# A hybrid decoder layer on one core: TensorE's expert pairs and SyncE's weight ring as loops, and other pieces at both ends

## The chip, the core and the metric

The kernel runs on one core of a Trainium2 chip. Five engines work beside each other, each with its own instruction stream: TensorE (PE in the rows, its weight loads PEld), VectorE (DVE), ScalarE (ACT), GpSimd (POOL) and SyncE (SP), which here issues nearly all DMAs. They meet only at semaphores: an instruction waits until a counter has reached a value. The metric is the device time of one execution in microseconds, the median of several runs. All 16 DMA engines of the core serve all queues.

## The reference, cut to what matters

One decoder layer for 256 tokens of width 1024, all in float32. Three token mixers (a diagonal state-space layer, attention over a sliding window, attention into a memory) are merged by gates and projected; then comes a mixture of 32 experts, of which each token uses its best four:

```python
logits = (t @ w_router + b_router)
top_vals, top_idx = lax.top_k(logits, TOP_K)
comb = jnp.sum(jax.nn.one_hot(top_idx, N_EXPERTS) * softmax(top_vals)[..., None], axis=1)
for e in range(N_EXPERTS):
    hid = t @ w1[e] + b1[e]                      # 1024 -> 2048
    x_glu = jnp.minimum(hid[:, ::2], 7.0)
    x_lin = jnp.clip(hid[:, 1::2], -7.0, 7.0)
    act = x_glu * jax.nn.sigmoid(1.702 * x_glu) * (x_lin + 1.0)
    out = out + comb[:, e:e + 1] * (act @ w2[e] + b2[e])   # 1024 -> 1024
```

The experts' weights are 32 x 12 MiB, 384 MiB of the 453 MB that the kernel moves.

## The kernel before, in words

**Stages.** From 0 to about 345 us come the mixers, the projection and the router; the weights of these go through a ring of four slots. Then come the experts, two at a time: 16 pairs. For each expert at most 64 tokens are gathered by a matmul with a one-hot matrix, go through both weight matrices, and are scattered back into the output, which stays in PSUM. (Should an expert have more than 64 tokens, later passes under `If(most > SLOTS)` repeat the stage; their code stands in the program behind the first pass and is jumped over here.)

**Weights.** A first matrix is four units of 2 MiB (`W1_UNITS`), a second one two (`W2_UNITS`). Units go through a ring of 12 slots (`UNITS`); the first ten (`WHOLE`) are filled by one DMA, the other two, which lie in two places, by two. One turn of the ring is one pair. SyncE issues the DMAs of 192 units in the order `FEED`, each after a wait: `used` counts the units that TensorE has gone through (`y_full` stands in for the last unit of a second matrix). In the kernel before, Python writes out every one of these waits and DMAs, with constants.

**TensorE's pair.** `pair(i)` takes the first matrix of expert 2i, the second of 2i - 1, the first of 2i + 1, the second of 2i. Work on other stages is put between the steps k or r of a matrix: the scatter of an earlier expert (`scatter`, L1514), the transposes of activations (`act_transposes`, L1481), the transposes of the one-hot matrices (L1546), the gather of the next pair (`gather`, L1426). `first_matrix` (L1455, biases L1469) and `second_matrix` (L1498) wait for `landed` of each unit in `arrived`. All 16 pairs of the first pass are written out with constants; only the later passes loop with `pe.Fori`, and in those `act_transposes` puts a 128x128 transpose ahead, since its index is no Python number.

VectorE and ScalarE loop over the pairs 1 to 14 already (L2090 and L987 are the loops' own lines).

**The ends.** At the start x comes in two DMAs of 512 KB (L402), the weights of u, the first projection, in four pieces of 512 KB (L396, L399); TensorE transposes x (L1037) after `x_in`, VectorE and ScalarE copy the transposes to `hT`, and u's matmuls (L1077) begin when a piece is there. At the end the second matrix of expert 31 has the scatter of expert 30 between its steps (after r = 3); ScalarE copies the last result (L935) into `y_sb`, the buffer that this scatter has read, the last scatter follows, VectorE and ScalarE copy the output from PSUM (L2100, L1003), and SyncE issues the four stores (L528).

Of the kernel before, what the change touches and what calls it, by code (L numbers as in the profile page):

```python
# [109 lines left out]
for _m, _e in FEED:  # L110
    FIRST_UNIT[_m, _e] = sum(W1_UNITS if _f == 1 else W2_UNITS for _f, _ in FEED[:FEED.index((_m, _e))])
TOTAL_UNITS = EXPERTS * (W1_UNITS + W2_UNITS)


def hybrid_layer(nc, x, mem, positions, attn_norm_g, mem_norm_g, w_in, b_gate,
# [6 lines left out]
    with ctx:  # L122
# [3 lines left out]
        def sem(name):  # L126
            return ctx.enter_context(nc.semaphore(name))
# [164 lines left out]
        u_part_in = [sem(f"u_part_in{i}") for i in range(3)]  # L292
        x_in = [sem(f"x_in{t}") for t in range(TT)]
        mem_in, gprm_in, roots_ready = sem("mem_in"), sem("gprm_in"), sem("roots_ready")
# [68 lines left out]
        def _(sp):  # L363
# [146 lines left out]
            feed_half(UNITS, 1)  # L510
            for u in range(UNITS + 1, TOTAL_UNITS):
                if u == UNITS + W1_UNITS:
# [8 lines left out]
                feed(u)  # L521

            def store_outputs(p):

                for t in range(TT):
                    for n in range(2):
                        sp.wait_ge(out_ready_act if n else out_ready, p * TT + (t + 1))
                        sp.dma_start(out[P * t:P * t + P, 512 * n:512 * n + 512],  # L528
                                     out_sb[:, t, 512 * n:512 * n + 512]).then_inc(out_done, 16)

# [154 lines left out]
        def _(act):  # L685
# [41 lines left out]
            for t in range(TT):  # L727
                act.wait_ge(x_in[t], 16)
                if t:
                    act.wait_ge(sq_done, t)  # L730
                square(xres[:, t, :], t)
# [200 lines left out]

            def empty_y(e, c, b=YB):
                act.wait_ge(y_full, e + (c + 1))
                nc.scalar.copy(y_sb[:, :], ps[:, b, :]).then_inc(y_ready, 1)  # L935

# [7 lines left out]
            def moe(p, first_pass):  # L944
# [49 lines left out]
                empty_y(p * EXPERTS, EXPERTS - 1, H0)  # L994
# [20 lines left out]
        def _(pe):  # L1015
# [41 lines left out]
            for t in range(TT):  # L1057
                pe.wait_ge(x_in[t], 16)
                for h in range(2):
                    transposes(f"xT{t}{h}", [xres[:, t, P * k:P * k + P] for k in range(4 * h, 4 * h + 4)])  # L1060
                if t == 0:
                    pe.wait_ge(gprm_in, 16)
                    transposes("gparam", [gprm[:, :]])

            def first_products():
# [3 lines left out]
                for k in range(KD):  # L1069
                    if k == 6:  # L1070
                        wait_block("u")
                    elif k % 2 == 0:
                        pe.wait_ge(u_part_in[k // 2], 16)
                    for t in range(TT):
# [363 lines left out]

            def first_matrix(eg, par, wait_hid, between, expert=None):

# [4 lines left out]
                for k in range(KD):  # L1445
                    if k % 2 == 0 and expert is None:
                        pe.wait_ge(again[k // 2], (eg + (par + 1 - EXPERTS)) * 16)
# [12 lines left out]
                    if k % 2 == 1:  # L1460
                        ins.then_inc(w1_again_used if expert is None else used, 1)
                    if k in between:
# [22 lines left out]

            def second_matrix(eg, c, expert=None, between={}, src=actT, b=YB):
                pe.wait_ge(actT_ready, eg + (c + 1))
                for r in range(KD):
                    if r % 4 == 0 and expert is None:
                        pe.wait_ge(again[W1_UNITS + r // 4], (eg + (c + 1 - EXPERTS)) * 16)  # L1490
# [11 lines left out]
                    if r == 3:  # L1502
                        ins.then_inc(w2_again_used if expert is None else used, 1)
                    if r == KD - 1:
# [3 lines left out]

            def scatter(eg, par, c, final=False):

                pe.wait_ge(y_ready, eg + (c + 1))
                for t in range(TT):
                    for h in range(2):
                        ins = mm(acc[t][h], scT[SLOTS * h:SLOTS * h + SLOTS, par, P * t:P * t + P],  # L1514
                           y_sb[SLOTS * h:SLOTS * h + SLOTS, :], start=False, stop=False,
                           skip_group_check=True)
# [3 lines left out]
            def moe(p, first_pass):  # L1520
# [9 lines left out]

                def pair(i, first=False, last=False, expert=None):

# [36 lines left out]
                    if first:  # L1569
# [5 lines left out]
                        if first_pass:  # L1575
# [7 lines left out]
                    first_matrix(e, 0, True, {2: lambda: scatter(e, 0, -2),  # L1583
                                              4: lambda: act_transposes(e, 1, -1)}, x0)
                    second_matrix(e, -1, before)
# [3 lines left out]
                    first_matrix(e, 1, True, between, x1)  # L1589
# [543 lines left out]
```

## Time and profile before

| | |
|---|---|
| median of 3 runs | 1263.11 us (1263.05 to 1263.55) |
| the profiled execution | 1262.92 us, span 1261.2 us |
| granted TensorE clock | 0.999 |
| PE busy | 1229.6 us, 97% |
| DVE, ACT, POOL busy | 293.4, 226.8, 92.5 us |
| DMA | 453.15 MB, mean 359 GB/s |
| instruction packets of PE's queue | 58, 0.95 MB |

The span runs from the first to the last instruction; the time beside it holds what lies around. PE's busy time counts matmuls whose ends are modelled, so a PE that is called busy may still wait a little. A chain of waits goes back from the last instruction to what released each step. Where it goes through a DMA, the DMA was what came last.

### The profile page before, as it was taken

How to read it: one execution, taken by the hardware profiler on the slowest of the kernel's cores; microseconds unless marked ns; L12 is line 12 of the kernel's file. 1: busy time of each engine (PE TensorE's matmuls, PEld its weight loads, DVE VectorE, ACT ScalarE, POOL GpSimd, SP SyncE). 2: the span in 40 equal slices, each digit the busy share in tenths (PEclk: the TensorE clock that was granted, in tenths of full speed). 3: DMA queues.
4: the chain of work that ended last, by engine and by line, in shares of the span. 5: the costliest groups of instructions: out<-in, count | busy, mean ns of one | idle time of the engine just before them, and what ended most of it. 6: DMA issues, size and time to landing. Idle time of an engine off the chain costs nothing.

```text
span 1261.2 us, 16571 instructions
## 1 busy us (share of the span) xinstructions
PE 1229.6 (97%) x7067; PEld 577.0 (46%) x7067; DVE 293.4 (23%) x692; ACT 226.8 (18%) x429; POOL 92.5 (7%) x190
## 2 busy tenths in 40 slices
PE   9999999999999999999999999999999999899997
PEld 4447888887533334343333434333333324243422
DVE  5976126313211021010102101010211101010101
ACT  3315447500211111010111101011110101010101
POOL 1394800000200000000000000000000000000000
PEclk9999999999999999999999999999999999999999
DMA  9833428176899999999999999999999999999995
GB/s 294 277 135 85 153 60 300 67 272 249 354 415 419 429 425 428 426 427 426 428 425 427 425 428 426 425 428 423 429 425 427 426 426 427 426 427 427 426 426 204
DMA packets 67919, 453.15 MB, mean 359 GB/s; under 512 B 15862, under 2 KB 17992, under 8 KB 39048
## 3 DMA queue, kind: packets, MB, share of 16 engines
q1 hardware_dynamic: 67664, 452.05, 87.6%
q8 instruction: 58, 0.95, 0.3%
q14 instruction: 13, 0.11, 0.0%
q10 hardware_dynamic: 184, 0.04, 0.0%
HBM read 448.79 MB, written 1.05 MB: 357 GB/s over the span
## 4 chain that ended last, share of the span: by engine, by line
PE 77%; DMA 20%; ACT 1%; DVE 1%; SPq 0%; issue 0%; another core or an unknown queue 0%; DVEq 0%
PE ps L1455 28%; DMA arena<-in_w_mlp 20%; PE ps L1212 12%; PE ps L1498 11%; PE ps L1052 7%; PE ps L1514 4%; PE ps L1426 4%; PE ps L1295 2%; PE ps L1481 2%; PE ps L1469 2%; PE ps L1077 1%; PE ps L1037 1%; PE ps L1546 1%; DMA arena<-in_w_in 1%; PE ps L1199 0%; ACT arena L697 0%
## 5 line engine op out<-in xcount | busy, mean ns | idle before, releaser
L1455 PE MATMUL ps<-arena 128*64 128x512 f32 x1928 | 441.2, 597 | 14.7 <-DMA arena<-in_w_mlp 14.3
L1455 PEld LDWEIGHTS ps<-arena 128*64 128x64 f32 x1928 | 131.1, 136 | 266.0 <-issue 245.9
L1498 PE MATMUL ps<-arena 128*64 128x512 f32 x1016 | 230.1, 597 | 4.3 <-DMA arena<-in_w_mlp 4.2
L2045 DVE TENSOR_SCALAR arena<-ps 128x512 f32<-128x512 f32 x32 | 22.1, 691 | 744.7 <-PE ps L1469 744.7
L1212 PE MATMUL ps<-arena 128*128 128x256 f32 x704 | 155.4, 380 | 0.1
L1212 PEld LDWEIGHTS ps<-arena 128*128 128x128 f32 x704 | 132.6, 190 | 20.5 <-issue 3.0
L1498 PEld LDWEIGHTS ps<-arena 128*64 128x64 f32 x1016 | 68.4, 136 | 151.5 <-issue 140.3
L1052 PE MATMUL ps<-arena 128*128 128x512 f32 x192 | 82.9, 592 | 0.0
L1426 PEld LDWEIGHTS ps<-arena 128*128 128x128 f32 x480 | 55.8, 191 | 24.3 <-issue 24.3
L929 ACT ACTIVATE arena<-arena 128x512 f32<-128x512 f32 x32 | 37.5, 1172 | 150.0 <-DVE arena L2045 150.0
L1514 PE MATMUL ps<-sq,arena 64*128 64x512 f32 x256 | 63.6, 615 | 0.7 <-ACT sq L935 0.7
L925 ACT COPY arena<-ps 128x512 f32<-128x512 f32 x32 | 18.8, 587 | 239.0 <-PE ps L1481 239.0
L1426 PE MATMUL ps<-arena 128*128 128x128 f32 x480 | 61.6, 281 | 0.0
L1052 PEld LDWEIGHTS ps<-arena 128*128 128x128 f32 x192 | 36.3, 190 | 45.0 <-issue 45.0
L935 ACT COPY sq<-ps 128x512 f32<-128x512 f32 x32 | 18.8, 586 | 149.1 <-PE ps L1498 149.1
L1481 PEld LDWEIGHTS ps<-ident,arena 64*64 64x64 f32 x1024 | 32.3, 134 | 26.0 <-issue 26.0
L1514 PEld LDWEIGHTS ps<-sq,arena 64*128 64x128 f32 x256 | 22.0, 186 | 41.8 <-issue 40.2
L955 ACT COPY arena<-ps 128x512 f32<-128x512 f32 x16 | 9.4, 586 | 154.7 <-PE ps L1546 154.7
L920 ACT COPY arena<-ps 128x512 f32<-128x512 f32 x31 | 18.2, 586 | 104.2 <-PE ps L1426 99.8
L1481 PE MATMUL ps<-ident,arena 64*64 64x64 f32 x1024 | 36.7, 221 | 0.0
L2052 DVE TENSOR_TENSOR arena<-arena 128x512 f32<-128x512 f32 x32 | 35.1, 1096 | 1.1
L1469 PE MATMUL ps<-arena,bias_row 32*64 32x512 f32 x256 | 34.8, 613 | 0.0
(213 smaller groups left out, 736.2 us busy)
## 6 DMA issues: line engine op xcount, KB each, us to landing
arena<-in_w_mlp SPq DMA_DIRECT2D x159, 2048.0 KB, 38.6
arena<-in_w_mlp SPq DMA_DIRECT2D x50, 1024.0 KB, 35.1
arena<-in_w_in SPq DMA_DIRECT2D x10, 2048.0 KB, 8.3
xres<-in_w_mlp SPq DMA_DIRECT2D x16, 1024.0 KB, 38.3
arena<-in_w_mem_kv SPq DMA_DIRECT2D x2, 2048.0 KB, 12.6
arena<-in_w_br_swa SPq DMA_DIRECT2D x2, 2048.0 KB, 12.3
arena<-in_w_out SPq DMA_DIRECT2D x2, 2048.0 KB, 8.5
arena<-in_w_in SPq DMA_DIRECT2D x4, 512.0 KB, 7.7
```

What stands on the lines that cost most here:

```text
L929: nc.scalar.activation(act_sb.rearrange("p n (i c) -> p n i c", i=4), hid_g.rearrange("p n (c i) -> p n i c", i=4), ACT.Sigmoid, scale=ALP ...
L1052: ins = mm(o, lhs[:, k, P * t:P * t + P], w[:, k, :], start=(k == 0), stop=(k == KD - 1))
L1212: ins = mm(o[:, SEQ * c:SEQ * c + SEQ], w[:, k, P * ch:P * ch + P], rhs[:, k, :], start=(k == 0), stop=(k == kn - 1), skip_group_check=True)
L1295: ins = mm(o, merged[:, k, P * t:P * t + P], w[:, k, :], start=(k == 0), stop=(k == KD - 1))
L1426: ins = mm(ps[:, b, P * k:P * k + P], h2[:, t, P * (4 * n + k):P * (4 * n + k) + P], onehot[:, t, :], start=(t == 0), stop=(t == TT - 1), ...
L1455: ins = mm(ps[SLOTS * h:SLOTS * h + SLOTS, H0 + n, :], hgT[:, k, SLOTS * par:SLOTS * par + SLOTS], w[:, 512 * q:512 * q + 512], start=(k = ...
L1469: ins = mm(ps[SLOTS * h:SLOTS * h + SLOTS, H0 + n, :], bias_row[rows, par, :], b1_sb[rows, :], start=False, stop=True, skip_group_check=True)
L1481: ins = mm(ps[s, TB, col:col + SLOTS], act_sb[s, n, SLOTS * j:SLOTS * j + SLOTS], ident[s, s], start=(n == 0 and j == 0), stop=(n == 1 and ...
L1498: ins = mm(ps[SLOTS * o:SLOTS * o + SLOTS, b, :], src[:, r, :], w[:, 512 * o:512 * o + 512], start=(r == 0), stop=(r == KD - 1), skip_grou ...
L1514: ins = mm(acc[t][h], scT[SLOTS * h:SLOTS * h + SLOTS, par, P * t:P * t + P], y_sb[SLOTS * h:SLOTS * h + SLOTS, :], start=False, stop=Fals ...
L2045: V.tensor_scalar(hid_g, h[:, :, :, 0], LIMIT, None, ALU.min).then_inc(glu_in, 1)
L2052: V.tensor_tensor(a, hid_l.rearrange("p n (c i) -> p n i c", i=4), a, ALU.mult).then_inc(act_ready, 1)
```

## The change

TensorE writes out pair 0 and pair 15 alone. Pairs 1 to 7 and 8 to 14 are two loops (`pe.Fori`), whose waits for weights count by the loop's register (`arrived_in`). SyncE writes out the first two turns of the ring and the last; turns 2 to 14 are a loop (`turn`). The tables `TURN_OF`, `SECOND_ENDS` and `PAIR_AT` say which unit stands in which slot of a turn. Since the pair's index is a register there, `act_transposes` (unchanged) adds its 128x128 transpose.

At the ends: x comes in four DMAs of 256 KB with a semaphore each; u's weights come as k = 0, k = 1, k = 2 and 3, k = 4 to 7. In the last pair the transposes of the last activations stand after r = 3 instead of 4; the scatter of expert 30 comes after the whole second matrix of expert 31; ScalarE copies the last result into a buffer of its own (`y_last`); ScalarE issues the two stores of the output's right half.

```diff
+TURN_OF = ([(1, 0, 2), (1, 0, 3), (2, -1, 0), (2, -1, 1)] + [(1, 1, j) for j in range(4)]
+           + [(2, 0, 0), (2, 0, 1), (1, 2, 0), (1, 2, 1)])
+SECOND_ENDS = {3: 0, 9: 1}
+PAIR_AT = {(1, 0): 0, (2, -1): 4, (1, 1): 6, (2, 0): 10}
...
+        y_last = at(75, 512)
...
-                    for i in range(3):
-                        sp.dma_start(slot8[:, 2 * i:2 * i + 2, :], src[:, 2 * i:2 * i + 2, :])\
-                            .then_inc(u_part_in[i], 16)
-                    slot8, src = slot8[:, 6:8, :], src[:, 6:8, :]
+                    for i, ks in enumerate((slice(0, 1), slice(1, 2), slice(2, 4))):
+                        sp.dma_start(slot8[:, ks, :], src[:, ks, :]).then_inc(u_part_in[i], 16)
+                    slot8, src = slot8[:, 4:8, :], src[:, 4:8, :]
...
-                sp.dma_start(xres[:, t, :], x[P * t:P * t + P, :]).then_inc(x_in[t], 16)
+                for h in range(2):
+                    sp.dma_start(xres[:, t, 512 * h:512 * h + 512],
+                                 x[P * t:P * t + P, 512 * h:512 * h + 512]).then_inc(x_in[t][h], 16)
...
-            for u in range(UNITS + 1, TOTAL_UNITS):
+            for u in range(UNITS + 1, 2 * UNITS):
...
+            def turn(g, last=False):
+                for s in range(UNITS):
+                    if s in SECOND_ENDS:
+                        sp.wait_ge(y_full, g * 2 + (SECOND_ENDS[s] - 2))
+                    else:
+                        sp.wait_ge(used, g * 10 + (s - 8 - sum(1 for x in SECOND_ENDS if s > x)))
+                    m, de, j = (2, 1, s - WHOLE) if last and s >= WHOLE else TURN_OF[s]
+                    src = weights(m, g * 2 + de, j)
+                    if s < WHOLE:
+                        sp.dma_start(units[s], src).then_inc(landed[s], 16)
+                        continue
+                    for i in range(2):
+                        sp.dma_start(halves[s][i], src[:, 2048 * i:2048 * i + 2048])\
+                            .then_inc(last_landed if last and (s, i) == (UNITS - 1, 1) else landed[s], 16)
+            with sp.Fori(2, TURNS_OF_RING - 1) as g:
+                turn(g)
+            turn(TURNS_OF_RING - 1, last=True)
...
+                    act.wait_ge(out_ready_act, p * TT + (t + 1))
+                    act.dma_start(out[P * t:P * t + P, 512:D], out_sb[:, t, 512:D]).then_inc(out_done, 16)
...
+            def arrived_in(i, m, de, j):
+                u = WHOLE + PAIR_AT[m, de] + j
+                s, extra = u % UNITS, u // UNITS
+                if s >= WHOLE:
+                    pe.wait_ge(landed[s], i * 32 + 32 * extra)
+                else:
+                    pe.wait_ge(landed[s], i * 16 + 16 * (extra + (s == 0)))
+                return halves[s]
...
-                    second_matrix(e, 0, x0, {4: odd_transposes} if last else {2: lambda: next_gather(1)})
+                    second_matrix(e, 0, x0, {3: odd_transposes} if last else {2: lambda: next_gather(1)}, loop=loop)
...
-                    for i in range(EXPERTS // 2):
-                        pair(i, first=(i == 0), last=(i == EXPERTS // 2 - 1), expert=2 * i)
-                        if i == EXPERTS // 4:
-                            pe.wait_ge(count_ready, 1)
-                            most = pe.value_load(count[0:1, 0:1], min_val=0, max_val=SEQ)
+                    pair(0, first=True, expert=0)
+                    with pe.Fori(1, EXPERTS // 4) as i:
+                        pair(i, loop=i)
+                    pe.wait_ge(count_ready, 1)
+                    most = pe.value_load(count[0:1, 0:1], min_val=0, max_val=SEQ)
+                    with pe.Fori(EXPERTS // 4, EXPERTS // 2 - 1) as i:
+                        pair(i, loop=i)
+                    pair(EXPERTS // 2 - 1, last=True, expert=EXPERTS - 2)
...
-                second_matrix(eg0, EXPERTS - 1, EXPERTS - 1 if first_pass else None,
-                              {3: lambda: scatter(eg0, 0, EXPERTS - 2)}, actT_last, H0)
-                scatter(eg0, 1, EXPERTS - 1, final=True)
+                second_matrix(eg0, EXPERTS - 1, EXPERTS - 1 if first_pass else None, {}, actT_last, H0)
+                scatter(eg0, 0, EXPERTS - 2)
+                scatter(eg0, 1, EXPERTS - 1, True, y_last)
```

TensorE where one pair ends and the next begins, in the kernel before: the end of a second matrix (L1498), the next pair's first matrix (L1455), a scatter (L1514) and the transposes of activations (L1481).

```order
L1498 MATMUL ps<-arena 64x512 [waits landed9]
L1498 MATMUL ps<-arena 64x512 x7
L1455 MATMUL ps<-arena 64x512 [waits landed10,hid_free,gather_ready]
L1455 MATMUL ps<-arena 64x512 x7
...
L1514 MATMUL ps<-sq,arena 128x512 [waits y_ready]
...
L1481 MATMUL ps<-ident,arena 64x64 [waits act_ready]
L1481 MATMUL ps<-ident,arena 64x64 x15
```

The same place in the changed kernel (L1542 is the second matrix, L1497 the first, L1639 the loop, L1518 the transpose put ahead, L1523 those of the activations); the first two rows stand at the body's end, the others at its head.

```order
L1542 MATMUL ps<-arena 64x512 [waits landed9]
L1542 MATMUL ps<-arena 64x512 x7
L1639 REGISTER_ALU
L1639 COMPARE_AND_BRANCH
...
L1474 REGISTER_ALU [waits hid_free,gather_ready]
L1497 MATMUL ps<-arena 64x512 [waits landed10]
L1497 MATMUL ps<-arena 64x512 x7
...
L1558 MATMUL ps<-sq,arena 128x512 [waits y_ready]
...
L1518 MATMUL ps<-ident 128x128 [waits act_ready]
L1523 MATMUL ps<-ident,arena 64x64 x16
```

A branch stands between two matrices that followed each other directly, the waits of the pair's head are done at a register step, and one transpose more stands ahead of the sixteen.

TensorE at the very end, before: the last activations' transposes (L1481) stand inside the second matrix of expert 30, a scatter inside that of expert 31.

```order
L1498 MATMUL ps<-arena 64x512 [waits landed9]
L1498 MATMUL ps<-arena 64x512
L1481 MATMUL ps<-ident,arena 64x64 [waits act_ready,actT_ready]
...
L1498 MATMUL ps<-arena 64x512 x6
L1498 MATMUL ps<-arena 64x512 [waits landed10,actT_ready]
...
L1514 MATMUL ps<-sq,arena 128x512 [waits y_ready]
...
L1498 MATMUL ps<-arena 64x512 [waits landed11]
...
L1498 MATMUL ps<-xres,arena 64x512 [waits last_landed]
...
L1514 MATMUL ps<-sq,arena 128x512 [waits y_ready]
```

And now (L1523 the transposes, L1542 the second matrices, L1558 the scatters):

```order
L1523 MATMUL ps<-ident,arena 64x64 [waits act_ready,actT_ready]
...
L1542 MATMUL ps<-arena 64x512 [waits landed9]
...
L1542 MATMUL ps<-arena 64x512 [waits landed10,actT_ready]
...
L1542 MATMUL ps<-arena 64x512 [waits landed11]
...
L1542 MATMUL ps<-xres,arena 64x512 [waits last_landed]
...
L1558 MATMUL ps<-sq,arena 128x512 [waits y_ready]
...
L1558 MATMUL ps<-arena 128x512 [waits y_ready]
```

The transposes went ahead of the wait for `landed9`, the scatter of expert 30 behind the wait for `last_landed`, and the last scatter reads the new buffer.

## Rows read from the trace of the kernel before

**Rows 1.** The page's forty slices: DMA's busy share, and what it moved.

```profile
DMA  9833428176899999999999999999999999999995
GB/s 294 277 135 85 153 60 300 67 272 249 354 415 419 429 425 428 426 427 426 428 425 427 425 428 426 425 428 423 429 425 427 426 426 427 426 427 427 426 426 204
```

**Rows 2.** Stretches: length, PE, PEld, DVE, ACT, POOL busy (records), clock, DMA, GB/s.

```profile
400.00:900.00 500.00, 500.00 (x2936) 189.55 (x2933) 75.32 (x162) 58.09 (x81) 0.00 (x0) 1.00 1.01 426
900.00:1240.00 340.00, 321.11 (x1896) 118.80 (x1892) 46.95 (x94) 36.92 (x51) 0.00 (x0) 1.00 1.00 425
```

**Rows 3.** The chain of waits, 800 to 1000 us: start, duration, what.

```profile
815.67 0.59 PE ps L1546 x4
...
870.80 0.59 PE ps L1546 x4
...
928.34 0.59 PE ps L1546 x4
...
987.20 0.59 PE ps L1546 x4
```

**Rows 4.** The chain of waits, the last pair.

```profile
1224.22 0.59 PE ps L1546 x4
```

**Rows 5.** PE's waits after 900 us: total us, times, longest.

```profile
PE ps L1455 <- DMA arena<-in_w_mlp: 14.3, 12, 1.3
PE ps L1498 <- DMA arena<-in_w_mlp: 4.2, 7, 1.1
```

**Rows 6.** DMA queues, 400 to 900 us, PE's instructions: packets, MB, share of 16 engines.

```profile
q8 instruction: 24, 0.39, 0.3%
```

**Rows 7.** The same from 385 to 1170 us.

```profile
q8 instruction: 35, 0.57, 0.3%
```

**Rows 8.** Branches by line: times, ns least/median/most, first and last start us.

```profile
L1610 PEldq COMPARE_BRANCH  x1: 3347/3347/3347, 1252.9 to 1252.9; - x1
L2090 DVEq COMPARE_BRANCH  x14: 50/56/62, 444.0 to 1179.6; - x14
L987 ACTq COMPARE_BRANCH  x14: 40/45/54, 451.0 to 1186.6; - x14
```

**Rows 9.** Line L1434, 495 to 510 us, the next pair's wait; columns as in rows 8.

```profile
L1434 PEldq EVENT_SEMAPHORE  x1: 51/51/51, 501.5 to 501.5; - x1
```

**Rows 10.** Timeline of the weight loads there: start, us, engine, line, what.

```profile
505.41 0.14 PEld L1455 LDWEIGHTS ps<-arena 128*64 128x64 f32 x2 [0.28 <-issue]
```

**Rows 11.** DMA issues: number, KB each, median us to landing.

```profile
arena<-in_w_mlp SPq DMA_DIRECT2D x159, 2048.0 KB, 38.6
...
br_bc<-in_b_router SPq DMA_DIRECT2D x1, 16.0 KB, 7.5
```

**Rows 12.** Timeline of the head: start, us, engine, line, what.

```profile
0.80 0.87 SPq L402 DMA_DIRECT2D xres<-in_x  x2
...
6.47 1.29 DVE L1639 TENSOR_TENSOR arena<-ps,gT_all 128x512 f32<-128x512 f32 x2
...
8.30 3.70 PE L1077 MATMUL ps<-arena 128*128 128x512 f32 x8 [1.05 <-DMA arena<-in_w_in]
```

**Rows 13.** Timeline of the tail.

```profile
1236.38 1.11 DVE L2052 TENSOR_TENSOR arena<-arena 128x512 f32<-128x512 f32 x1
...
1238.10 1.08 PE L1498 MATMUL ps<-arena 128*64 128x512 f32 x4 [0.32 <-DMA arena<-in_w_mlp]
...
1239.11 1.15 PE L1481 MATMUL ps<-ident,arena 64*64 64x64 f32 x32
...
1252.91 1.99 PE L1514 MATMUL ps<-sq,arena 64*128 64x512 f32 x8 [0.69 <-ACT sq L935]
...
1254.79 1.82 SPq L528 DMA_DIRECT2D layer_out<-arena  x4
```

**Rows 14.** Stretches near the end; columns as in rows 2.

```profile
1248.00:1249.00 1.00, 1.00 (x6) 0.20 (x4) 0.00 (x0) 0.00 (x0) 0.00 (x0) 1.00 0.02 8
1249.00:1251.00 2.00, 2.00 (x12) 0.72 (x10) 0.00 (x0) 0.00 (x0) 0.00 (x0) 1.00 0.00 0
```

More of the change, by code:

```diff
@@ L112 @@
 TOTAL_UNITS = EXPERTS * (W1_UNITS + W2_UNITS)
+TURNS_OF_RING = TOTAL_UNITS // UNITS
+TURN_OF = ([(1, 0, 2), (1, 0, 3), (2, -1, 0), (2, -1, 1)] + [(1, 1, j) for j in range(4)]
+           + [(2, 0, 0), (2, 0, 1), (1, 2, 0), (1, 2, 1)])
+SECOND_ENDS = {3: 0, 9: 1}
+PAIR_AT = {(1, 0): 0, (2, -1): 4, (1, 1): 6, (2, 0): 10}
 def hybrid_layer(nc, x, mem, positions, attn_norm_g, mem_norm_g, w_in, b_gate,
@@ L292, in hybrid_layer @@
         u_part_in = [sem(f"u_part_in{i}") for i in range(3)]
-        x_in = [sem(f"x_in{t}") for t in range(TT)]
+        x_in = [[sem(f"x_in{t}{h}") for h in range(2)] for t in range(TT)]
         mem_in, gprm_in, roots_ready = sem("mem_in"), sem("gprm_in"), sem("roots_ready")
@@ L521, in _ @@
                 feed(u)
+            def turn(g, last=False):
[15 more added lines that the diff above has]
+            turn(TURNS_OF_RING - 1, last=True)
             def store_outputs(p):
                 for t in range(TT):
[L526 to L529, printed above, removed]
+                    sp.wait_ge(out_ready, p * TT + (t + 1))
+                    sp.dma_start(out[P * t:P * t + P, 0:512], out_sb[:, t, 0:512]).then_inc(out_done, 16)
             sp.wait_ge(count_ready, 1)
@@ L727, in _ @@
             for t in range(TT):
-                act.wait_ge(x_in[t], 16)
+                for h in range(2):
+                    act.wait_ge(x_in[t][h], 16)
                 if t:
@@ L931, in sigmoid, with empty_y @@
                                      scale=ALPHA).then_inc(sig_done, 1)
-            def empty_y(e, c, b=YB):
+            def empty_y(e, c, b=YB, y=y_sb):
                 act.wait_ge(y_full, e + (c + 1))
-                nc.scalar.copy(y_sb[:, :], ps[:, b, :]).then_inc(y_ready, 1)
+                nc.scalar.copy(y[:, :], ps[:, b, :]).then_inc(y_ready, 1)
             def first_quarters():
@@ L993, in moe @@
                     most = act.value_load(count[0:1, 0:1], min_val=0, max_val=SEQ)
-                empty_y(p * EXPERTS, EXPERTS - 1, H0)
+                empty_y(p * EXPERTS, EXPERTS - 1, H0, y_last)
                 return most
@@ L1057, in _ @@
             for t in range(TT):
-                pe.wait_ge(x_in[t], 16)
                 for h in range(2):
+                    pe.wait_ge(x_in[t][h], 16)
                     transposes(f"xT{t}{h}", [xres[:, t, P * k:P * k + P] for k in range(4 * h, 4 * h + 4)])
@@ L1069, in first_products @@
                 for k in range(KD):
-                    if k == 6:
+                    if k == 4:
                         wait_block("u")
-                    elif k % 2 == 0:
-                        pe.wait_ge(u_part_in[k // 2], 16)
+                    elif k < 3:
+                        pe.wait_ge(u_part_in[k], 16)
                     for t in range(TT):
@@ L1437, in arrived, with first_matrix @@
                 return halves[u % UNITS]
-            def first_matrix(eg, par, wait_hid, between, expert=None):
+            def arrived_in(i, m, de, j):
[6 more added lines that the diff above has]
+                return halves[s]
+            def first_matrix(eg, par, wait_hid, between, expert=None, loop=None):
                 if wait_hid:
@@ L1445, in first_matrix @@
                 for k in range(KD):
-                    if k % 2 == 0 and expert is None:
+                    if k % 2 == 0 and loop is not None:
+                        unit = arrived_in(loop, 1, par, k // 2)
+                    elif k % 2 == 0 and expert is None:
                         pe.wait_ge(again[k // 2], (eg + (par + 1 - EXPERTS)) * 16)
@@ L1460, in first_matrix @@
                     if k % 2 == 1:
-                        ins.then_inc(w1_again_used if expert is None else used, 1)
+                        ins.then_inc(w1_again_used if expert is None and loop is None else used, 1)
                     if k in between:
@@ L1484, in act_transposes, with second_matrix @@
                 ins.then_inc(actT_full, 1)
-            def second_matrix(eg, c, expert=None, between={}, src=actT, b=YB):
+            def second_matrix(eg, c, expert=None, between={}, src=actT, b=YB, loop=None):
                 pe.wait_ge(actT_ready, eg + (c + 1))
                 for r in range(KD):
-                    if r % 4 == 0 and expert is None:
+                    if r % 4 == 0 and loop is not None:
+                        unit = arrived_in(loop, 2, c, r // 4)
+                    elif r % 4 == 0 and expert is None:
                         pe.wait_ge(again[W1_UNITS + r // 4], (eg + (c + 1 - EXPERTS)) * 16)
@@ L1502, in second_matrix @@
                     if r == 3:
-                        ins.then_inc(w2_again_used if expert is None else used, 1)
+                        ins.then_inc(w2_again_used if expert is None and loop is None else used, 1)
                     if r == KD - 1:
@@ L1507, in second_matrix, with scatter @@
                         between[r]()
-            def scatter(eg, par, c, final=False):
+            def scatter(eg, par, c, final=False, y=y_sb):
                 pe.wait_ge(y_ready, eg + (c + 1))
@@ L1514, in scatter @@
                         ins = mm(acc[t][h], scT[SLOTS * h:SLOTS * h + SLOTS, par, P * t:P * t + P],
-                           y_sb[SLOTS * h:SLOTS * h + SLOTS, :], start=False, stop=False,
+                           y[SLOTS * h:SLOTS * h + SLOTS, :], start=False, stop=False,
                            skip_group_check=True)
@@ L1529, in moe, with pair @@
                     gather(p * 16, 1, YB)
-                def pair(i, first=False, last=False, expert=None):
+                def pair(i, first=False, last=False, expert=None, loop=None):
                     e = 2 * i
@@ L1583, in pair @@
                     first_matrix(e, 0, True, {2: lambda: scatter(e, 0, -2),
-                                              4: lambda: act_transposes(e, 1, -1)}, x0)
-                    second_matrix(e, -1, before)
+                                              4: lambda: act_transposes(e, 1, -1)}, x0, loop)
+                    second_matrix(e, -1, before, loop=loop)
                     between = {2: lambda: scatter(e, 1, -1), 3: slot_transposes, 6: even_transposes}
@@ L1588, in pair @@
                         between[4] = lambda: next_gather(0)
-                    first_matrix(e, 1, True, between, x1)
-                    second_matrix(e, 0, x0, {4: odd_transposes} if last else {2: lambda: next_gather(1)})
+                    first_matrix(e, 1, True, between, x1, loop)
+                    second_matrix(e, 0, x0, {3: odd_transposes} if last else {2: lambda: next_gather(1)}, loop=loop)
                 most = None
                 if first_pass:
-                    for i in range(EXPERTS // 2):
-                        pair(i, first=(i == 0), last=(i == EXPERTS // 2 - 1), expert=2 * i)
-                        if i == EXPERTS // 4:
-                            pe.wait_ge(count_ready, 1)
-                            most = pe.value_load(count[0:1, 0:1], min_val=0, max_val=SEQ)
+                    pair(0, first=True, expert=0)
[6 more added lines that the diff above has]
+                    pair(EXPERTS // 2 - 1, last=True, expert=EXPERTS - 2)
                 else:
```

## The prediction

> **What bounds the kernel now.** I read the page's slices first. From the tenth of forty slices on, DMA stands at nine tenths or more and moves about 426 GB/s [rows 1], while PE is called 97% busy. Two full engines cannot both be the bound, so I cut the expert stage in two [rows 2]: from 400 to 900 us PE is busy for all 500 us, from 900 to 1240 us for 321 of 340, and DMA runs at the same rate in both. The reader is to see that PE loses something after 900 us and DMA nothing anywhere.
>
> The chain of waits says what. One pair of experts is one period of the four transposes of L1546. Between 815.67 and 870.80 us the period is 55.13 us, PE work back to back; between 928.34 and 987.20 us it is 58.86 us [rows 3]. A pair needs 24 MiB of weights, and 25.17 MB at 426 GB/s are 59.1 us. So PE enters the stage behind a stock of landed weights, gains 3.7 to 4 us a pair on the DMA, has used up the stock by about 900 us, and then goes at the DMA's pace. The list of waits agrees: PE's waits for weights (14.3 and 4.2 us) all lie after 900 us [rows 5]. The end is therefore set by when the last weights land, plus a fixed tail.
>
> What PE can lose without moving the end follows: from 870.80 us six periods of 55.13 us would have brought it to 1201.6 us, and it was there at 1224.22 us [rows 4]. That is 22.6 us, or 1.6 us for each of the 14 pairs that the change puts into loops.
>
> **The change part by part.**
>
> *TensorE's loops.* Two loops of seven iterations: 12 taken back edges, two entries that fall through. Each iteration adds two 128x128 transposes ahead of those of the activations; four of that kind take 0.59 us [rows 3], so 28 of them cost 28 x 0.147 = 4.1 us of PE. Below zero they can't go, and at the longest record of such a shape would still stay under 9 us. The register steps and the waits that stand alone run on the sequencer, which is ahead of the array: the wait that opens the next pair was done at 501.5 us, its first matmul began at 505.41 us [rows 9, 10], a lead of 3.9 us. Behind such a wait stand only matmuls of the same pair, whose operands it guards anyway.
>
> What the back edge costs decides the rest. A taken branch of DVE's loop takes 0.05 to 0.06 us; PE's one taken branch, at the very end, over the code of the later passes, took 3.347 us [rows 8]. DVE's loop holds 18 engine records a turn (162 in the 500 us from 400 to 900), PE's body some 650 (5,869 in the same stretch) [rows 2], and 35 instruction packets were fetched from 385 to 1170 us [rows 7], 2.5 a pair. I take PE's back edge to behave as its long jump, not as DVE's short one: the page it goes back to is not kept. The bounds are 0.05 us and, under a busy DMA, 7.5 us (the landing time of a 16 KB load that was issued into a busy queue [rows 11]; the long jump was made when the queues were empty). I take 5.0 us, nearer to the row of the same operation. Of that 3.9 us lie under the sequencer's lead, 1.1 us shows: 12 x 1.1 = 13.2 us. With the transposes PE loses 17.3 us, less than the 22.6 us it has: 0 at the end. Were that cover gone, all 17.3 us would count.
>
> The rule that speaks against this edit stands in the Trainium skill, Runtime: NRT & Kernel Launch, section "Instruction fetch mechanics": a sequencer prefetches straight on, and a taken branch to a page outside its window waits for that page. The 3.347 us row agrees; no run shown here has a loop that spans pages. By the rule the sum is the one I make here; without it, it is the first rival's.
>
> *Instruction traffic.* 24 instruction packets, 0.39 MB, took 0.3% of 16 engines over 500 us [rows 6]: 24 us of one engine, 1.0 us a packet, or 1.5 us of the whole DMA for 24. If pages are fetched anew each time round, a loop of 2.5 to 2.7 pages touches 3 or 4 and one ahead: 4 to 5 packets instead of 2.5, so some 26 more in 14 pairs. By bytes that is 26 x 16.4 KB at 426 GB/s = 1.0 us, by engine time 26 x 1.0 / 16 = 1.6 us. It falls on the bound: I take +1.0 us (if nothing is fetched anew, about 30 packets go: -1.2 to -1.9 us).
>
> *SyncE's loop.* The same transfers in the same order with the same counts; a wait, a register step or two and an issue for each. A transfer lands 38.6 us after its issue [rows 11], at 4.9 us each some eight deep, so a few tenths of a microsecond of register work and a branch of some 0.06 us (or one page fetch each turn) are hidden by that queue: 0, and no gain below. If PE runs later, slots come free later; its 17.3 us are less than half of the 38.6.
>
> *The head.* x comes in four pieces, u's first weights in pieces of 256 KB. PE begins u at 8.30 us, when the first 512 KB of the weights land; its inputs come from DVE's two copies, the first done at 7.1 us, the second at 7.76 us [rows 12]. 256 KB less at some 0.39 MB/us is 0.65 us earlier, 7.65 us, when the first matmul of each k has its copy and the second's is due: I take -0.6. The two issues more on SyncE (0.43 us each [rows 12]) lie beside transfers that are still running; if not, the head gives +0.3. From there to the experts the chain is PE work, so the weights' stream starts 0.6 us earlier too.
>
> *The tail.* The last weights trickle in until 1249 us: 8 GB/s are left in the microsecond before it [rows 14]. Before, PE put the scatter of the last but one expert ahead of them and then waited 0.69 us for ScalarE's copy [rows 13]. After: the transposes (1.08 us) go ahead of the weights that landed at 1238.1, their activations being ready at 1237.5; r = 4 to 7 end at 1242.6, the first half of the last expert at 1246.6, and its last two steps still wait for 1249.0 us. They end at 1250.9, the postponed scatter at 1252.8, under which ScalarE copies into its own buffer, and the last scatter starts at 1252.8 instead of 1252.91: 0.1 us, since the saved wait is taken back by the landing. The four stores were issued one after another by SyncE over 1.82 us [rows 13]; with two on ScalarE's queue the last starts some 0.3 us earlier. Together -0.4 us (bounds +0.2, and -1.0 if the landing weren't late).
>
> **The sum.** The profiled execution took 1262.92 us, its span 1261.2. 1262.92 - 0.6 - 0.4 + 1.0 + 0 = 1262.9 us; the median of the runs shown is 0.2 us higher, so 1263.0 us.
>
> **The rivals.**
>
> *The loops stay in the instruction memory.* Then the back edge costs 0.06 us and PE fetches nothing for 14 pairs. For it: DVE's and ScalarE's loops branch in 0.04 to 0.06 us. Against it: those bodies are a fraction of a page, and before, PE fetched a packet for each 245 records (5,869 in 24 packets [rows 2, 6]), as if only room just left behind were refilled. -1.2 to -1.9 us in place of +1.0: 1263.1 - 1.0 - 1.5 = 1260.6 us.
>
> *The back edge is not covered (slower).* Place: the sequencer at the end of each pair. From a stall of 3.9 + (22.6 - 4.1) / 12 = 5.4 us on, PE becomes the bound and each further tenth costs 1.2 us. For it: the fetch has to pass engines that are full, where at 1252.9 us they were empty. At 6.2 us: 12 x 2.3 + 4.1 - 22.6 = 9.1 us, 1272 us; at 7.5 us it would be 25 us. Against it: an instruction packet under load took 1.0 us of an engine, hardly more than its data takes, so it doesn't stand long in line.
>
> *The ends give more than I count,* -3.5 us, with the landing at the end moving ahead by some 2.5 us: 1260.6 us. For it, only half of the engines' time is used in the last 10 us; against it, nothing in the change spreads those packets.
>
> **How the numbers follow.** Within 0.2% (2.5 us) this kernel's time can't be told from no change. Forecast 0.48, resident loops 0.20, uncovered back edge 0.28, larger ends 0.04. The forecast's own range is 1261.0 to 1264.5 us. Faster takes half of the resident case, some of the larger ends and a small edge of the forecast: 0.16. Slower takes nearly all of the uncovered case and a little of the forecast: 0.28. The range reaches down to the resident case with its better figure and up to a stall of 6.3 us: 1259.8 to 1273.0.
>
> **What would show it.** The forecast: the stretch from 400 to 1240 us still at 426 GB/s; PE's period between 56 and 57 us early on and 59 later; PE's waits for weights fallen from 18.8 us to a few, not gone; some 60 instruction packets of PE's queue in the looped pairs instead of 35; PE's compare-and-branch near 5 us, 12 times. Resident loops: branches under 0.1 us and at most a dozen packets. Uncovered: no PE wait for weights left, DMA under nine tenths late, a period over 59 us. The head: u beginning at 7.7 us. The tail: the last scatter at 1252.8 and the last store's issue by 1255.9 us. I am wrong in the main if DMA is no longer full from 400 us on while PE's work per pair is unchanged.

## The result, and the profile after

The changed kernel took 1257.29 us (median of five runs, 1256.53 to 1258.14), the kernel before, beside it on the same chip, 1263.22 us (1263.05 to 1264.26): a ratio of 0.9949, 95% interval 0.9938 to 0.9959. I had forecast no change, 1263.0 us, in a range that began at 1259.8 us. The profiled execution took 1257.29 us, its span 1255.6 us instead of 1261.2 us.

What I took for the open question, the back edge of TensorE's loop, is answered by the branches (times, ns least/median/most, first and last start in us, as in [rows 8]):

```profile
L1639 PEldq COMPARE_BRANCH  x7: 76/208/233, 448.4 to 782.3; - x7
L1643 PEldq COMPARE_BRANCH  x7: 76/207/223, 837.9 to 1177.4; - x7
L1657 PEldq COMPARE_BRANCH  x1: 3682/3682/3682, 1246.7 to 1246.7; - x1
```

A branch that falls through takes 0.08 us, one that goes back 0.21 us, and only the jump over the code of the later passes still takes microseconds. TensorE's instruction queue from 385 to 1170 us, against 35 packets in [rows 7]:

```profile
q8 instruction: 5, 0.08, 0.0%
```

The loops stay in the instruction memory: three packets come when the first loop is first gone through (406 to 446 us), two at the second's first turn (802 and 826 us), and none in the turns behind. The pace of a pair is read from the four 128x128 transposes that stand once in it (L1590 after, L1546 in [rows 3]):

```profile
876.52 0.66 PE L1590 MATMUL ps<-ident,arena 128*128 128x128 f32 x4
932.17 0.66 PE L1590 MATMUL ps<-ident,arena 128*128 128x128 f32 x4
987.82 0.66 PE L1590 MATMUL ps<-ident,arena 128*128 128x128 f32 x4
```

The period is 55.65 us instead of 55.13. The two transposes that were added are the whole of the difference: from the start of one to the start of what follows it are 0.26 us. The timeline of the changed kernel has it:

```profile
828.88 0.33 PE L1518 MATMUL ps<-ident 128*128 128x128 f32 x1
829.14 1.15 PE L1523 MATMUL ps<-ident,arena 64*64 64x64 f32 x32
```

The branch doesn't show in the array's work. From the last steps of the second matrix ahead of the loop's end to the next first matrix the chain of waits has 4.44 us before and 4.45 us after (first before, then after):

```profile
832.36 4.44 PE ps L1498 x20
836.80 5.15 PE ps L1455 x24
```

```profile
837.88 4.44 PE ps L1542 x20
842.33 5.15 PE ps L1497 x24
```

So TensorE does 7.3 us more in 14 pairs, and yet the kernel ends earlier. The stretches of [rows 2] now:

```profile
400.00:900.00 500.00, 500.00 (x2934) 190.61 (x2932) 75.17 (x162) 58.05 (x81) 0.00 (x0) 1.00 1.01 427
900.00:1240.00 340.00, 331.37 (x1952) 123.84 (x1950) 46.96 (x94) 38.12 (x53) 0.00 (x0) 1.00 1.01 427
```

The rates are 1 and 2 GB/s above those before. That is the size of the rounding, but 0.3% of 840 us would already be 2.5 us, so these two rows decide nothing. What can be read is the very end. First the kernel before, then the changed one; the last three columns are clock, mean share of the 16 DMA engines and GB/s:

```profile
1241.00:1244.00 3.00, 2.91 (x16) 0.88 (x14) 0.00 (x0) 0.59 (x1) 0.00 (x0) 1.00 0.49 202
1244.00:1246.00 2.00, 2.00 (x12) 0.81 (x10) 0.00 (x0) 0.00 (x0) 0.00 (x0) 1.00 0.50 205
1246.00:1248.00 2.00, 2.00 (x10) 0.69 (x8) 0.00 (x0) 0.00 (x0) 0.00 (x0) 1.00 0.13 53
```

```profile
1241.00:1244.00 3.00, 3.00 (x16) 1.17 (x14) 0.00 (x0) 0.00 (x0) 0.00 (x0) 1.00 0.18 76
1244.00:1246.00 2.00, 2.00 (x12) 0.58 (x8) 0.00 (x0) 0.00 (x0) 0.00 (x0) 1.00 0.00 0
```

Before, one half of the engines had finished by 1241 us and the other half worked on until after 1246 us, with the last bytes after 1248 us [rows 14]. After, the engines finish nearly together, and the last bytes move before 1243 us. The last count of the last weights' semaphore comes at 1243.7 us instead of 1249.0 us: 5.3 us of the span's 5.6 us. The same shows in the median time from a 2 MB issue to its landing, which is the arrival of the slowest engine's part: 38.6 us in [rows 11], now

```profile
arena<-in_w_mlp SPq DMA_DIRECT2D x159, 2048.0 KB, 32.5
```

The trace holds 16 counts of a unit's semaphore for each 2 MB transfer; I read them as one for each engine, counted when its part has landed. Below are the times in us after the first of the 16, for one unit early in the expert stage, one in its middle and one near its end (named by the time of the last count). The last number is the unit's spread; how far an engine's count comes behind the first is its lag.

```
before,  437 us: 0.0 0.1 0.1 0.1 0.2 0.2 0.3 0.4 0.5 0.6 1.0 1.4 2.2 2.4 2.8 3.3
before,  793 us: 0.0 0.1 0.2 0.2 0.3 0.4 0.7 1.3 3.1 3.2 3.7 4.0 5.2 5.5 5.9 6.4
before, 1214 us: 0.0 0.1 0.2 0.2 0.3 0.4 0.7 1.3 6.7 7.8 7.8 8.3 8.5 8.6 9.1 9.5
after,   437 us: 0.0 0.1 0.3 0.4 0.5 0.7 0.7 0.7 0.8 0.9 1.1 1.2 1.3 1.6 1.7 1.8
after,   796 us: 0.0 0.2 0.4 0.5 0.6 0.8 0.8 0.9 0.9 1.1 1.3 1.5 1.6 1.8 1.9 2.5
after,  1214 us: 0.0 0.3 0.5 0.7 0.8 0.9 1.1 1.7 1.8 2.0 2.0 2.2 2.4 2.5 2.6 2.9
```

Before, eight engines stay together and the other eight fall back step by step, to 9.5 us: the last count stands at 4.9 us for the unit that landed at 704 us, at 6.4 us for that of 744, at 7.9 us for that of 903, at 9.5 us for that of 1101. From the first line to the third the sixteen lags together grow by 53.9 us, and 35 of TensorE's packets fell in that time: 1.5 us for each. After, the spread almost stands still. All engines are full from 400 us on, and an engine that has lost a microsecond doesn't win it back.

The tail after (timeline: start, us, engine, line, what):

```profile
1238.92 5.37 PE L1542 MATMUL ps<-arena 128*64 128x512 f32 x24 [1.25 <-DMA arena<-in_w_mlp]
1244.10 1.91 PE L1542 MATMUL ps<-xres,arena 128*64 128x512 f32 x8
...
1247.76 1.88 PE L1558 MATMUL ps<-arena 64*128 64x512 f32 x8
...
1249.54 1.20 SPq L556 DMA_DIRECT2D layer_out<-arena  x2
...
1250.52 0.36 ACTq L1033 DMA_DIRECT2D layer_out<-arena  x1
```

The last scatter starts 5.15 us earlier than in [rows 13] (1252.91), and from there to the end of the span it is 7.84 us instead of 8.29: together the 5.6 us.

### The profile page after: what moved, and what is told of

Its sections match the earlier page's. It is cut to its first block, busy times and chain, and to the rows that moved or that the text cites. A ratio compares the mean times of both kernels' runs of the same rounds, so it can differ in the third digit from the quotient of the medians.

```text
span 1255.6 us, 17307 instructions
## 1 busy us (share of the span) xinstructions
PE 1236.1 (98%) x7095; PEld 583.5 (46%) x7095; DVE 293.3 (23%) x692; ACT 226.7 (18%) x429; POOL 92.7 (7%) x190
## 4 chain that ended last, share of the span: by engine, by line
PE 84%; DMA 8%; SPq 5%; ACT 1%; DVE 1%; issue 1%; POOL 1%; ACTq 0%; DVEq 0%; POOLq 0%
PE ps L1497 31%; PE ps L1542 15%; PE ps L1242 10%; DMA arena<-in_w_mlp 7%; PE ps L1082 7%; PE ps L1456 4%; PE ps L1558 4%; PE ps L1523 2%; PE ps L1325 2%; PE ps L1511 2%; SPq L542 2%; SPq L545 2%; SPq L447 2%; PE ps L1107 1%; PE ps L1590 1%; PE ps L1067 1%
## 5 line engine op out<-in xcount | busy, mean ns | idle before, releaser
L1497 PE MATMUL ps<-arena 128*64 128x512 f32 x1928 | 440.1, 597 | 6.9 <-DMA arena<-in_w_mlp 6.9
L1497 PEld LDWEIGHTS ps<-arena 128*64 128x64 f32 x1928 | 131.2, 137 | 256.4 <-issue 245.5
L1542 PE MATMUL ps<-arena 128*64 128x512 f32 x1016 | 229.0, 597 | 1.8 <-DMA arena<-in_w_mlp 1.6
L1542 PEld LDWEIGHTS ps<-arena 128*64 128x64 f32 x1016 | 68.8, 136 | 147.7 <-issue 143.2
L1558 PE MATMUL ps<-sq,arena 64*128 64x512 f32 x248 | 61.6, 615 | 0.0
L1558 PEld LDWEIGHTS ps<-sq,arena 64*128 64x128 f32 x248 | 21.3, 186 | 39.8 <-issue 39.8
L1523 PE MATMUL ps<-ident,arena 64*64 64x64 f32 x1024 | 36.7, 221 | 0.0
L1523 PEld LDWEIGHTS ps<-ident,arena 64*64 64x64 f32 x1024 | 32.4, 134 | 6.6 <-issue 3.2
```

Of the source, the lines that this page charges most:

```text
L1497: ins = mm(ps[SLOTS * h:SLOTS * h + SLOTS, H0 + n, :], hgT[:, k, SLOTS * par:SLOTS * par + SLOTS], w[:, 512 * q:512 * q + 512], start=(k = ...
L1523: ins = mm(ps[s, TB, col:col + SLOTS], act_sb[s, n, SLOTS * j:SLOTS * j + SLOTS], ident[s, s], start=(n == 0 and j == 0), stop=(n == 1 and ...
L1542: ins = mm(ps[SLOTS * o:SLOTS * o + SLOTS, b, :], src[:, r, :], w[:, 512 * o:512 * o + 512], start=(r == 0), stop=(r == KD - 1), skip_grou ...
```

## The experiments

Theory A: TensorE's instruction packets fell on one half of the DMA engines, and the slowest engine sets when the last weights land; the resident loops (those that stay in the instruction memory) took the packets away. Rivals: B, the ends of the change; C, SyncE's loop; D, TensorE's slower pace or the place of its waits.

**One part of the change at a time.** Four kernels, from the diff's parts:

```
e1_ends     x, u, scatter order, stores as after;  PE and SP written out as before
e2_loops    PE and SP loops;                       head and tail as before
e3_pe_loop  PE loops;                              all else as before
e4_sp_loop  SP loop;                               all else as before
```

> Only the ends of the change (x in four pieces, u's first weights in 256 KB pieces, the scatter of the last but one expert after the last weights, two stores on ScalarE's queue); TensorE's pairs and SyncE's ring are written out as before. Theory A (TensorE's 30 instruction packets fell on one half of the DMA engines and made the last weights land late): about 1263 us, between 1262.2 and 1263.3, 35 packets on TensorE's instruction queue between 385 and 1170 us, and a last landing near 1249 us. Rival B (the ends make the gain): 1257 to 1258 us. Rival C (SyncE's loop makes it): as A.

> Both loops, with the head and the tail of the kernel before. Theory A: 1257.5 to 1258 us, 5 packets on TensorE's instruction queue between 385 and 1170 us, last landing near 1243.7 us. Rival B: 1263 us, and a landing near 1249 us. Rival C: as A.

> TensorE's loops alone; SyncE's ring written out, head and tail as before. Theory A: 1257.5 to 1258.5 us (SyncE's own packets, two or three, stay). Rival C (SyncE's loop makes the gain): 1263 us, with a landing near 1249 us even though TensorE fetches only 5 packets. Rival B: 1263 us.

> SyncE's loop alone; TensorE's pairs written out, head and tail as before. Theory A: 1262.5 to 1263.3 us with 35 packets and a landing near 1249 us. Rival C: 1257.5 us. Rival B: 1263 us.

Measured, against 1263.83 us for the kernel before: e1 1262.76 us (ratio 0.9992, 0.9983 to 1.0001), e2 1257.91 us (0.9949, 0.9936 to 0.9963), e3 1257.94 us (0.9953, 0.9939 to 0.9967), e4 1263.73 us (0.9996, 0.9987 to 1.0005). TensorE's loops alone make the gain; B and C fall. e1 is 1.1 us below the kernel before, but its interval includes no difference, so whether the ends give something is open. The same stretch near the end, first in e4, then in e3, goes with the packets (36 and 5 from 385 to 1170 us):

```profile
1241.00:1244.00 3.00, 3.00 (x44) 1.62 (x42) 0.00 (x0) 0.59 (x1) 0.00 (x0) 1.00 0.51 213
```

```profile
1241.00:1244.00 3.00, 3.00 (x14) 0.98 (x15) 0.00 (x0) 0.00 (x0) 0.00 (x0) 1.00 0.01 3
```

**Half of the loops.** TensorE's second loop is written out, the first kept:

```diff
-                    with pe.Fori(EXPERTS // 4, EXPERTS // 2 - 1) as i:
-                        pair(i, loop=i)
+                    for i in range(EXPERTS // 4, EXPERTS // 2 - 1):
+                        pair(i, expert=2 * i)
```

> The changed kernel with the second of TensorE's loops (seven pairs) written out and the first kept. Theory A: half of the packets come back, some 17 of 35 to 40, and half of the lag: 1259.5 to 1260.5 us, the DMA engines' spread growing only in the second half. A rival by which having no loop at the end or any loop at all decides: 1263 us or 1257.3 us.

1259.93 us, ratio 0.9973 (0.9963 to 0.9982), with this from 385 to 1170 us:

```profile
q8 instruction: 21, 0.34, 0.2%
```

16 packets more than after, and nearly half of the gain of 5.9 us gone (1259.93 - 1257.29 = 2.6 us). The unit that landed at 797 us was spread over 2.4 us, the one at 1214 us over 7.0 us: the lag grows only while packets come.

**Is it the packets, or TensorE's pace?** The changed kernel with more work for TensorE and no more packets:

```diff
                 if not isinstance(eg, int):
-                    nc.tensor.transpose(ps[:, TB, 0:P], ident[:, :], ident[:, :])
+                    for _ in range(2):
+                        nc.tensor.transpose(ps[:, TB, 0:P], ident[:, :], ident[:, :])
```

> The changed kernel with one more 128x128 transpose at each of the 28 places in the loops: 28 x 0.15 us = 4.1 us more of TensorE's work and no packet more. TensorE waits 8.5 us for weights in the changed kernel; if these are slack, the time stays at 1257.3 us and the waits fall to some 4 us. If TensorE's pace sets the end in any part, up to 1261.4 us. By rival D, where a slower pace keeps the DMA engines in step, no loss or a small gain.

1257.66 us, ratio 0.9958 (0.9941 to 0.9975): no change. TensorE's waits for weights (us in total, times, longest), first after, then here:

```profile
PE ps L1497 <- DMA arena<-in_w_mlp: 6.9, 6, 1.3
...
PE ps L1542 <- DMA arena<-in_w_mlp: 1.6, 2, 1.3
```

```profile
PE ps L1497 <- DMA arena<-in_w_mlp: 4.1, 4, 1.3
PE ps L1543 <- DMA arena<-in_w_mlp: 1.8, 2, 1.1
```

They fell from 8.5 to 5.9 us. What was added is less than the 4.1 us that I expected: the period of a pair is 55.87 us (934.15 - 878.28, from L1591's transposes) instead of 55.65, or 3.1 us in 14 pairs. So most of it was taken from the waits, and nothing of it is seen at the end: TensorE has slack, and a slower pace by itself gives nothing. The rest of D falls with e5 and e9 below, where TensorE's loops and their waits stay as they are and an engine falls back all the same.

**Packets from an engine that does nothing else.** GpSimd is idle in the expert stage. Behind its last work it executes waits that have long been met, once written out and once in a loop (two of the waits below make one instruction):

```diff
+            for _ in range(160 * 128):            # e5; e9: 80 * 128
+                pool.wait_ge(consts, 1)
```

```diff
+            with pool.Fori(0, 160) as i:          # e6; e10: 0, 80
+                for _ in range(128):
+                    pool.wait_ge(consts, 1)
```

> The changed kernel, and on GpSimd, which is idle in the expert stage, 10,240 more instructions written out behind its last work: waits on a semaphore that has long had its value. They touch no data; they only have to be fetched, some 80 packets of 8 KB. Theory A (instruction packets delay the DMA engine that they fall on): the packets of this queue took 0.3 to 0.6 us each with empty engines; 80 of them on 8 engines put these 3 to 6 us behind, so the last weights land as late again and the time is 1260 to 1263 us; if they fall on all 16 engines alike, 1.5 to 3 us and no skew, 1259 to 1260 us. Rival D (TensorE's slower pace in the loops or the place of its waits keeps the engines in step, not the packets): 1257.3 us plus the bytes, 0.66 MB at 427 GB/s or 1.5 us at most, spread evenly, with a landing at 1243.7 to 1245 us.

> The control to the run beside it: the same 10,240 waits on GpSimd, but as 160 turns of a loop of 64, so that they are executed and hardly fetched. Theory A and rival D: 1257.3 us, last landing near 1243.7 us, and a packet or two on GpSimd's instruction queue in the expert stage. If executing them costs by itself (semaphore traffic), it shows here: over 1258.5 us.

e5 took 1307.48 us, ratio 1.0355 (1.0338 to 1.0372), far more than either theory had it. Its instruction queues from 385 to 1170 us:

```profile
q14 instruction: 69, 0.57, 0.2%
q8 instruction: 5, 0.08, 0.0%
```

All of GpSimd's packets hit one engine: of the unit that landed at 845 us, fifteen parts came within 3.5 us and one 27.7 us after the first. Theory A had the mechanism, but "on 8 engines" was carried over from TensorE's packets and was wrong for GpSimd's. Near the end 15 engines are done and one works on:

```profile
1280.00:1290.00 10.00, 9.66 (x72) 3.79 (x70) 1.37 (x2) 1.32 (x3) 0.00 (x0) 1.00 0.06 25
```

0.06 is one sixteenth, and 25 GB/s is about a sixteenth of 427. The loss, 50.2 us over after, is some 0.63 us for each of 80 packets, though the record of one shows 0.31 us. Some 0.65 MB of instructions cost 4% of a kernel that moves 452 MB.

The control e6 took 1264.63 us (1.0012, 1.0002 to 1.0022), which neither theory had foreseen, and doesn't settle it: its waits, at 90 ns each, outlasted the rest of the kernel,

```profile
L711 POOLq EVENT_SEMAPHORE  x10240: 17/43/43, 341.7 to 1262.3; - x197
```

while its last store was issued at 1249.73 us. So the pair was run again with half as many:

> The changed kernel with half as many waits written out on GpSimd: 5,120, or 40 packets of 8 KB. With twice as many, 79 packets all fell on one and the same DMA engine, and the time rose by 50.2 us, 0.64 us a packet. Theory A in this form (one engine's own stream of weights is what ends last, and each packet delays it by 0.64 us): 1257.3 + 40 x 0.64 = 1283 us, the spread of the landings growing to 23 to 26 us by 800 us and standing still from there. Rival E (the loss comes from the ring running dry once the lag passes its depth of some 32 us, so half the lag costs much less): 1258 to 1265 us.

> The control to the run beside it: the same 5,120 waits as 80 turns of a loop of 64. The loop of 160 turns ran until 1262.3 us, 88 ns a wait, and by itself set the end of that run; this one is over by some 800 us. Theory A: 1257.3 us and a last landing near 1243 us. If executing waits by itself disturbs the DMA engines: over 1259 us.

e9: 1278.87 us, ratio 1.0123 (1.0108 to 1.0139). e10: 1256.64 us, ratio 0.9951 (0.9936 to 0.9967), the time of the changed kernel, with the same waits executed. E, the ring running dry, falls as the source of the loss: half of the packets cost 21.6 us. That is 0.54 us for each, less than I had carried over, but the lag grows alike in both runs: by 19.1 us over 29 packets in e9 (units of 465 and 798 us), by 20.9 us over 33 in e5 (units of 470 and 845 us), or 0.66 and 0.63 us a packet. What reaches the end is the lag of the last unit, 24.6 us in e9, less the 3.5 us that the changed kernel has there anyway: 21.1 us. In e5 the lag stops at 30 to 32 us from about 900 us on. There the other engines lose time too (the DMA share from 900 to 1000 us is 0.97, not 1.01), as if they waited for free slots of the ring, which was not tested. In e9 the spread is 24.1 us at 798 us and 24.8 us at 1216 us, in e10 2.4 and 2.5 us. The end of e9, from the queue of packets to the one engine that is left:

```profile
q14 instruction: 37, 0.30, 0.1%
```

```profile
1240.00:1250.00 10.00, 10.00 (x76) 3.75 (x72) 0.00 (x0) 1.17 (x2) 0.00 (x0) 1.00 0.20 86
1250.00:1260.00 10.00, 9.81 (x76) 3.34 (x72) 3.10 (x4) 1.90 (x3) 0.00 (x0) 1.00 0.07 27
```

**The head.** The changed kernel with x and u's weights in the pieces of before (the lines for u and for the waits are left out here):

```diff
-                for h in range(2):
-                    sp.dma_start(xres[:, t, 512 * h:512 * h + 512],
-                                 x[P * t:P * t + P, 512 * h:512 * h + 512]).then_inc(x_in[t][h], 16)
+                sp.dma_start(xres[:, t, :], x[P * t:P * t + P, :]).then_inc(x_in[t], 16)
...
```

> The changed kernel with the head of the kernel before (x in two pieces, the first three quarters of u's weights in three pieces of 512 KB); loops and tail stay. My step on the head (u begins 0.6 us earlier and the whole chain with it): 1257.9 us. As the two traces read (u begins 0.2 us earlier, and the same work at 254 and 309 us is not earlier): 1257.0 to 1257.5 us, no difference.

1256.48 us, ratio 0.9946 (0.9932 to 0.9959): not slower than the changed kernel. The head of the change gives nothing. None of the kernels tried is faster than the changed one by more than can be measured.

## Why the prediction was wrong, step by step

- **The bound** was right: from 400 us on the DMA stream and a nearly fixed tail set the end, and TensorE's time doesn't. e8 shows it, and so do the last counts of the weights: in every run but e6 the span ends 11.9 to 13.2 us behind them, at 1243.7 us after, at 1265.2 us in e9 and at 1291.5 us in e5. What the step left open is which of the 16 engines comes last.
- **The transposes** cost nothing at the end, as I had it, but were sized too small: 0.147 us came from four in a row, and one that stands alone takes 0.26 us, so the 28 are 7.3 us and not 4.1.
- **The back edge** is the first step that failed. "The page it goes back to is not kept": it is. I took 5.0 us and it is 0.21 us. The rule that I weighed (Trainium skill, Runtime: NRT & Kernel Launch, "Instruction fetch mechanics": a taken branch out of a window of two pages waits for the fetch) doesn't hold for this loop, whose turn has 653 records in 55.65 us (5,866 in 500 us), or 2.7 of the packets of [rows 6]. The 128 KiB that the same section gives TensorE's instruction memory would hold three packets of 16 KB with room to spare; that agrees with what the trace shows, and I had passed over it. TensorE's own time was covered either way, with 0 at the end; but this step gave the next one its sign.
- **The instruction traffic** is the step that made the time wrong, in sign and in size. I wrote "by engine time 26 x 1.0 / 16 = 1.6 us", took +1.0 us, and so spread the packets evenly over the engines. Packets went away instead of being added; but the resident rival, which had that right, had 1.2 to 1.9 us for 30 packets where TensorE's loops alone gave 5.9 us (e3). A stream that is dealt out in equal parts to 16 full engines ends with its slowest engine. 35 packets between the units of 437 and 1214 us moved the late eight engines' mean lag from 1.8 to 8.3 us, 1.5 us of an engine for each packet that I had at 1.0. (The range's lower end, 1259.8 us, is also 0.4 us below what that rival's better figure gives, 1263.1 - 1.0 - 1.9 = 1260.2; the result lies under both.)
- **Larger ends**, the third rival, had the right place, a landing that comes ahead (by 5.3 us, where it had 2.5), but not the cause, and I dismissed it with "nothing in the change spreads those packets". The sign that I had noted for it (half of the engines' time is used in the last 10 us) should have led to the question which work was not shared out evenly.
- **SyncE's loop** at 0 was right (e4).
- **The head** at -0.6 us was not found. u begins at 8.09 us, not at 7.7: x's four issues take 1.83 us on SyncE instead of 0.87 [rows 12], and all of u's transfers start that much later. What was left of it is gone further on: the same matmul stands at 253.67 us before and at 253.91 us after. The first two lines are after's head, the next is before's matmul, the last after's:

```profile
0.79 1.83 SPq L410 DMA_DIRECT2D xres<-in_x  x4
...
8.09 1.98 PE L1107 MATMUL ps<-arena 128*128 128x512 f32 x4
```

```profile
253.67 2.61 PE L1212 MATMUL ps<-arena 128*128 128x256 f32 x11
```

```profile
253.91 2.40 PE L1242 MATMUL ps<-arena 128*128 128x256 f32 x10
```

- **The tail** at -0.4 us fits the traces: the wait for ScalarE's copy is gone, and from the last scatter to the end of the span it is 0.45 us less. From the last count of the weights to the end of the span are 11.9 to 12.2 us in all profiles with the new tail but e6's, and 12.2 to 13.2 us in the four with the old one. By itself it is below what the times of the runs can tell (e1).

## What to carry to other kernels

Where all DMA engines are full to the end, ask which engine ends last: a DMA share near one half in the last microseconds means that some engines had more to do. Count instruction packets by the engine that they fall on, not over all 16, and at more than their recorded time. A long written-out stretch on TensorE or on GpSimd, even one that does nothing else, then cost time here; SyncE's, of 192 records from 385 to 1170 us, didn't (e4). A loop that stays in the instruction memory takes the cost away for a branch of 0.21 us a turn, which TensorE's array did not feel.

## What the runs showed of the hardware that was not expected

- TensorE's loop of 2.7 instruction packets a turn stayed in its instruction memory: 5 packets in 785 us instead of 35, and 0.21 us for a taken branch.
- TensorE's 16 KB packets delayed eight of the 16 DMA engines, GpSimd's 8 KB packets only one. That all 16 serve all queues, as it stands at the start, holds for the weights' queue, not for these. Why these engines, no run here shows.
- A packet delays the stream of its engine by more than its own record: about 1.5 us against 1.07 us (16 KB, median of 35), and 0.63 to 0.66 us against 0.31 us (8 KB). What the rest of the time is stays open.
- An engine that has fallen behind does not catch up: in e9 its lag was 24.1 us at 798 us and 24.8 us at 1216 us.
